# Two and a half more expert tiles held beside the weight ring, with the residual stream spilled to memory

**Trace summary.** The page is one execution under the profiler, slowest core; times in us unless marked ns, Lnnn a source line. Parts: engine busy times, 40 slices in busy tenths (PEclk is TensorE's granted clock), DMA queues, the critical chain, the costliest instruction groups (busy, mean ns, idle before and its releaser), DMA issues.

```text
span 2293.1 us, 30415 instructions
## 1 busy us (share of the span) xinstructions
PE 2032.2 (89%) x11971; PEld 1214.0 (53%) x11972; DVE 786.5 (34%) x1836; ACT 456.6 (20%) x1059; POOL 189.3 (8%) x240
## 2 busy tenths in 40 slices
PE   6999999799977779988977777789999999999998
PEld 4566566444433335757533333344875575775574
DVE  1355574111111116646211111115456312466413
ACT  2142112111111112411211111111223112123112
POOL 1000001111111110000111111111000000000000
PEclk9999999999999999999999999999999999999999
DMA  9235649999999985587999999997342332343230
GB/s 378 110 129 236 257 153 375 424 426 426 427 425 426 426 362 209 220 359 257 424 424 425 424 425 426 425 419 272 132 179 112 112 147 110 147 166 135 93 140 19
DMA packets 63304, 640.95 MB, mean 280 GB/s; under 512 B 15916, under 2 KB 16468, under 8 KB 24288
## 3 DMA queue, kind: packets, MB, share of 16 engines
q1 hardware_dynamic: 42160, 588.39, 62.2%
q0 software_dynamic: 19984, 44.74, 5.5%
q10 hardware_dynamic: 1056, 6.37, 0.7%
HBM read 622.50 MB, written 44.17 MB: 291 GB/s over the span
## 4 chain that ended last, share of the span: by engine, by line
PE 63%; DMA 30%; DVE 4%; ACT 2%; issue 1%; SPq 0%; POOL 0%; DVEq 0%
DMA ring<-in_moe 25%; PE ps L887 11%; PE ps L1065 10%; PE ps L538 8%; PE ps L1079 6%; PE ps L1176 5%; PE ps L526 3%; PE ps L715 3%; DMA ring<-in_denseA 3%; PE ps L1248 2%; PE ps L893 2%; PE ps L1044 2%; PE ps L560 2%; PE ps L791 2%; PE ps L603 1%; DMA ring<-in_denseB 1%
## 5 line engine op out<-in xcount | busy, mean ns | idle before, releaser
L887 PE MATMUL ps<-ring,scr 128*64 128x256 f32 (+1 forms) x4736 | 651.2, 426 | 172.6 <-DMA ring<-in_moe 163.9
L887 PEld LDWEIGHTS ps<-ring,scr 128*64 128x64 f32 x4736 | 327.2, 137 | 471.1 <-DMA ring<-in_moe 229.7
L1884 DVE TENSOR_TENSOR scr<-ps,scr 128x512 f32<-128x512 f32 (+3 forms) x98 | 54.7, 558 | 564.9 <-PE ps L887 475.1
L1065 PE MATMUL ps<-ring,hT 128*128 128x512 f32 (+1 forms) x576 | 242.8, 573 | 0.0
L538 PE MATMUL ps<-ring,hT 128*128 128x512 f32 (+1 forms) x512 | 199.0, 547 | 0.5 <-ACT hT L1567 0.5
L1495 POOL DMA_INDIRECT ys_scratch<-scr,ytab x128 | 124.7, 974 | 810.9 <-DVE scr L2546 777.1
L1721 ACT ACTIVATE scr<-ps 128x512 f32<-128x512 f32 x64 | 38.2, 597 | 747.9 <-PE ps L887 680.9
L2546 DVE COPY scr<-ps 128x1024 f32<-128x1024 f32 x64 | 78.3, 1224 | 269.0 <-PE ps L887 243.4
L1065 PEld LDWEIGHTS ps<-ring,hT 128*128 128x128 f32 x576 | 106.6, 190 | 111.5 <-issue 108.6
L1567 ACT ACTIVATE scr<-ps 128x256 f32<-128x256 f32 (+2 forms) x168 | 71.2, 436 | 403.0 <-PE ps L526 402.9
L1079 PE MATMUL ps<-hT,ring 128*128 128x256 f32 x640 | 146.9, 384 | 0.0
(11 more groups left out here) (340 smaller groups left out, 2037.7 us busy)
## 6 DMA issues: line engine op xcount, KB each, us to landing
ring<-in_moe SPq DMA_DIRECT2D x189, 2048.0 KB, 16.0
ring<-in_denseB SPq DMA_DIRECT2D x48, 2048.0 KB, 7.8
ring<-in_denseA SPq DMA_DIRECT2D x36, 2048.0 KB, 16.1
scr<-ys_scratch POOLq DMA_DIRECT2D x6, 1024.0 KB, 7.5
modB<-mod_scratch POOLq DMA_DIRECT2D x10, 512.0 KB, 11.4
ring<-kv_scratch SPq DMA_DIRECT2D x2, 2048.0 KB, 8.6
tok_scratch<-hb POOLq DMA_DIRECT2D x6, 512.0 KB, 3.0
memT_scratch<-modB ACTq DMA_DIRECT2D x2, 1024.0 KB, 6.7
```

What stands on the lines that cost most here:

```text
L887: last = mm(out, lhs(c)[:, 0:64], w(c)[:, half * q:half * (q + 1)], start=(c == 0), stop=(c == n - 1))
L1065: last = mm(T["open"][:, 0:cols], hT16[:, c, t * P:(t + 1) * P], w[:, c, 0:cols], start=(c == 0), stop=(c == DC - 1))
L1884: return V.tensor_tensor(out, a, b, op)
```

**Starting point.**

| | before |
|---|---|
| median of 3 runs | 2287.87 us (2284.24 to 2293.01) |
| profiled execution | 2293.01 us, span 2293.1 us |
| TensorE matmul busy | 2032.2 us (89%) |
| VectorE / ScalarE busy | 786.5 / 456.6 us |
| DMA, whole span | 640.95 MB, mean 280 GB/s |
| chain that ended last | PE 63%, DMA 30%, of which ring<-in_moe 25% |
| TensorE idle before L887 for ring<-in_moe | 163.9 us |

**Task.**

```
def hier_moe(h, w_rg, b_rg, w_re, b_re, w1, w3, w2):
    ...                                   # route: a group, then 2 of its 8 experts
    xs = h[slot_tok].reshape(n_blocks, MOE_BLOCK, d_)
    def run(args):
        xb, e = args
        return (jax.nn.silu(xb @ w1[e]) * (xb @ w3[e])) @ w2[e]
    ys = lax.map(run, (xs, block_e)).reshape(-1, d_)
    return jnp.zeros_like(h).at[slot_tok].add(ys * slot_gate[:, None])
...
    y = hier_moe(tokens, ...)             # 512 tokens in layer 0, 256 in layer 1
    x = layer_norm(ALPHA * x + g2 * y[:b_ * s_].reshape(b_, s_, d_), ln2_g[l], ln2_b[l])
```

**Modification.** In layer 0, tile 3 gets a home in the four rows of `S`, and the first half of tile 7 one in two rows of `modB`. In layer 1, tile 5 gets a home in two rows of `S` and two of `hb`. `S` is therefore written to memory (`stream_scratch`) by ScalarE's queue when its rows are final, 2 MB in layer 0 and 1 MB in layer 1, and read back by the SyncE queue between the two `MEM_V` tiles; `combine` waits for it. In layer 1 the four gathered blocks go to four other places, so the loads of the `ln2` rows move to after the fourth expert.

```
--- before.py
+++ after.py
@@ -43,9 +43,8 @@
 SLOT_BLOCKS = (8, 4)
 XS_W = tuple(n * P + P for n in SLOT_BLOCKS)
 
-ASIDE = ((), (3, 7, 10))
-
-BLOCK_BUFFERS = (4, 2)
+ASIDE = ((3,), (3, 5, 7, 10))
+HALF_ASIDE = ((7,), ())
 NO_ROW = 4096
 ADA_TILES = 12
 IN2_TILES, OUT2_TILES, MEM_TILES = 12, 4, 5
@@ -225,9 +224,13 @@
     half_tile = TILE // 2
 
     low_mod, low_rows = (v[:, 2:4, :].rearrange("p a b -> p (a b)") for v in (modB, hb))
-    aside = ((),
-             ((S[:, 2:4, :].rearrange("p a b -> p (a b)"), low_rows), (low_mod, hT[:, half_tile:2 * half_tile]),
+    streams = [S[:, a:a + 2, :].rearrange("p a b -> p (a b)") for a in (0, 2)]
+    aside = ((streams,),
+             ((streams[1], low_rows), (streams[0], hb[:, 0:2, :].rearrange("p a b -> p (a b)")),
+              (low_mod, hT[:, half_tile:2 * half_tile]),
               (scr[:, 10400:10400 + half_tile], scr[:, 10400 + half_tile:10400 + 2 * half_tile])))
+    block_rows = ([hb[:, k % 4, :] for k in range(SLOT_BLOCKS[0])],
+                  [scr[:, 4096:5120], modB[:, 1, :], lnB[:, 0, :], lnB[:, 1, :]])
     assert 3 * XS_W[1] <= half_tile and 7168 + 5 * XS_W[1] <= 10400
     keys_new = lnB[:, :, :].rearrange("p a b -> p (a b)")
     memT = Carve(8192)(DC, 256)
@@ -331,12 +334,16 @@
     kv_d = nc.dram_tensor("kv_scratch", (DEPTH, P, TILE), F32, kind="Internal").ap()
     sums_d = nc.dram_tensor("sums_scratch", (DEPTH, 80, P), F32, kind="Internal").ap()
     tok_d = nc.dram_tensor("tok_scratch", (512, D), F32, kind="Internal").ap()
+    stream_d = nc.dram_tensor("stream_scratch", (512, D), F32, kind="Internal").ap()
 
 
     ys_d = nc.dram_tensor("ys_scratch", (2 * 4 * P, D), F32, kind="Internal").ap()
 
 
     aside_in = [[sem(f"aside_in{l}_{j}") for j in ASIDE[l]] for l in range(DEPTH)]
+    half_in = sem("half_in")
+    stream_final, stream_out = sem("stream_final"), sem("stream_out")
+    stream_back = [sem("stream_back0"), sem("stream_back1")]
     ring_full = [sem(f"ring_full{i}") for i in range(RING)]
     acc_full, acc_free = sem("acc_full"), sem("acc_free")
     av_full, av_free = sem("av_full"), sem("av_free")
@@ -851,7 +858,7 @@
                     for i in range(4):
                         c = 4 * j + i
                         last = nc.tensor.transpose(ps[:, bank, i * P:(i + 1) * P],
-                                                   hb[:, k % BLOCK_BUFFERS[l], c * P:(c + 1) * P], ident)
+                                                   block_rows[l][k][:, c * P:(c + 1) * P], ident)
                     last.then_inc(rows_T, 1)
 
             def blocks_taken(n):
@@ -905,6 +912,9 @@
                 q = in_ring(l, at) if type(i) is int else baseM[l] + at - len(ASIDE[l])
                 pe.wait_ge(ring_full[q % RING], i * 48 + 16 * (q // RING + 1))
                 flat = ring[:, q % RING, :, :].rearrange("p c n -> p (c n)")
+                if type(i) is int and at in HALF_ASIDE[l]:
+                    pe.wait_ge(half_in, 16)
+                    return lambda c: (low_mod if c * width < half_tile else flat)[:, c * width:(c + 1) * width]
                 return lambda c: flat[:, c * width:(c + 1) * width]
 
             def flag_of(i, u):
@@ -1340,7 +1350,12 @@
 
             def expert_tile(at):
 
-                dense(lambda i: d["moe"][l][tile_of(*in_order[at])], 1, in_ring(l, at))
+                src, g = d["moe"][l][tile_of(*in_order[at])], in_ring(l, at)
+                if at in HALF_ASIDE[l]:
+                    sp_.dma_start(slot(g)[:, half_tile:2 * half_tile], src[:, half_tile:2 * half_tile]
+                                  ).then_inc(ring_full[g % RING], 16)
+                else:
+                    dense(lambda i: src, 1, g)
 
             if l > 0:
                 sp_.wait_ge(*free_when["turned", l])
@@ -1350,8 +1365,17 @@
             if l > 0:
                 sp_.wait_ge(*free_when["routed", l])
                 sp_.wait_ge(rows_out, 16 * 9)
+                load_aside(2)
+                load_aside(3)
+                sp_.wait_ge(tok_out, 16 * 6)
+                sp_.wait_ge(stream_out, 16 * 6)
                 load_aside(1)
-                load_aside(2)
+            else:
+                sp_.wait_ge(mod_used, 1)
+                sp_.dma_start(low_mod, d["moe"][l][tile_of(*in_order[HALF_ASIDE[l][0]])][:, 0:half_tile]
+                              ).then_inc(half_in, 16)
+                sp_.wait_ge(stream_out, 16 * 4)
+                load_aside(0)
             for at in range(2, 6 * UNROLL - 1):
                 if at not in ASIDE[l]:
                     expert_tile(at)
@@ -1379,7 +1403,11 @@
                         sp_.dma_start(ring[:, in_ring(l, 3 * E + k) % RING, :, :].rearrange("p c n -> p (c n)"),
                                       d["moe"][l][e * 3 + k]).then_inc(o[n], 16)
                 sp_.wait_ge(o["y"], OVERFLOW[l])
-            dense(lambda i: d["denseB"][l][MEM_V[i]], 2, in_ring(l, 3 * E))
+            dense(lambda i: d["denseB"][l][MEM_V[0]], 1, in_ring(l, 3 * E))
+            for a in range(rows_of(l)):
+                sp_.dma_start(S[:, 2 * a:2 * a + 2, :], stream_d[2 * a * P:2 * (a + 1) * P, :].rearrange(
+                    "(t p) n -> p t n", p=P)).then_inc(stream_back[a], 16)
+            dense(lambda i: d["denseB"][l][MEM_V[1]], 1, in_ring(l, 3 * E + 1))
 
             for p in range(2):
                 sp_.wait_ge(comb_in[p], 16 * (1 + 2 * l))
@@ -1476,18 +1504,25 @@
             B0, K0 = blocks_before[l], slot_blocks_before[l]
             def gather(k):
 
-                n = BLOCK_BUFFERS[l]
-                if k >= n:
-                    pool.wait_ge(rows_T, 2 * (K0 + k - n + 1))
-                pool.indirect_dma_start(hb[:, k % n, :], None, tok_d,
+                if k >= 4:
+                    pool.wait_ge(rows_T, 2 * (K0 + k - 4 + 1))
+                pool.indirect_dma_start(block_rows[l][k], None, tok_d,
                                         bass.IndirectOffsetOnAxis(ap=slot_tok[:, k:k + 1], axis=0)
                                         ).then_inc(rows_in[k % 4], 16)
 
-            for k in range(min(6, SLOT_BLOCKS[l])):
+            def norm_rows_in():
+
+                load(lnB[:, 0, :], d["ln2_g"][l:l + 1, :].to_broadcast([P, D]), ln2_in)
+                load(lnB[:, 1, :], d["ln2_b"][l:l + 1, :].to_broadcast([P, D]), ln2_in)
+
+            for k in range(6 if l == 0 else 2):
                 gather(k)
             pool.wait_ge(kv_out, 16 * (2 * l + 1))
-            load(lnB[:, 0, :], d["ln2_g"][l:l + 1, :].to_broadcast([P, D]), ln2_in)
-            load(lnB[:, 1, :], d["ln2_b"][l:l + 1, :].to_broadcast([P, D]), ln2_in)
+            if l == 0:
+                norm_rows_in()
+            else:
+                gather(2)
+                gather(3)
             halves = ys_d.rearrange("r (h n) -> (r h) n", h=2)
 
             def rows_to_tokens(b, y, h, s):
@@ -1507,6 +1542,8 @@
                 if b == UNROLL - 1:
                     pool.wait_ge(rows_T, 2 * (K0 + SLOT_BLOCKS[l]))
                     load(memV.rearrange("p c t -> p (c t)"), memT_d[l], mem_in)
+                    if l > 0:
+                        norm_rows_in()
             for p in range(2):
                 pool.wait_ge(m_yw[p], 32 * ((B0 + E) // 2) + 16)
 
@@ -1668,11 +1705,20 @@
             def keys_out(k):
                 memory_out(keys_new[:, k * 512:(k + 1) * 512], scb(T["sc"]))
 
+            def stream_to_memory(t):
+
+                T["sf"] += 1
+                act.wait_ge(stream_final, T["sf"])
+                act.dma_start(stream_d[t * P:(t + 1) * P, :], S[:, t, :]).then_inc(stream_out, 16)
+
             T["sc"] += attention_units[l]
             for t in range(nt):
                 root_of_row(t)
+                if t > 0:
+                    stream_to_memory(t - 1)
                 for c in (0, 4):
                     copy_turned(hT8[:, c:c + 4, t * P:(t + 1) * P], 4)
+            stream_to_memory(nt - 1)
             keys_out(0)
             keys_out(1)
             act.wait_ge(idx_ready, l + 1)
@@ -2041,6 +2087,7 @@
             step(ts(y0, y0, gates[:, 0, t:t + 1], None, ALU.mult))
             step(stt(y0, y1, gates[:, 1, t:t + 1], y0, ALU.mult, ALU.add))
             step(tt(y0, y0, modB[:, t // 2, :], ALU.mult))
+            dve.wait_ge(stream_back[t // 2], 16 * (l + 1))
             ins = stt(S[:, t, :], S[:, t, :], ALPHA, y0, ALU.mult, ALU.add)
             if t < (4 if l < DEPTH - 1 else NX) - 2:
                 tell(ins, comb_used)
@@ -2325,7 +2372,7 @@
                 tell(V.tensor_copy(mx[:, 1:2], mx[:, 0:1]), tok_ready)
                 if t == nt - 1:
                     tell(V.tensor_copy(mx[:, 1:2], mx[:, 0:1]), mod_used)
-                step(affine(t, lnS[:, 0, :], lnS[:, 1, :]))
+                tell(affine(t, lnS[:, 0, :], lnS[:, 1, :]), stream_final)
                 if t > 0:
                     logits(t - 1)
             logits(nt - 1)
```

**Estimate beforehand.** The prediction took the DMA engines to set the pace while the experts run. Savings of 12.3 us less 2 (layer 0 ring), 1 (layer 1) and 1 (read-backs) gave 8.3 us, so 2279.5 us, between 2271 and 2288.

**After the run.** Run time went up by 0.65%.

The changed kernel takes 2305.45 us (2301.76 to 2307.17), the kernel before beside it 2291.09 us: a ratio of 1.0065, 95% interval 1.0049 to 1.0080, so about 15 us slower. The profiled execution of the changed kernel took 2301.76 us (span 2299.9 us), the shortest of its runs, so its trace shows a smaller loss than the medians.

What follows compares the result with a forecast made beforehand.

Steps and rivals of the forecast that it cites:

- 0.06 for slower: Whole kernel: the chance given to ending slower, beside 0.33 for faster by over 0.5% and 0.61 for within 0.5%.
- 12.3: Both layers' expert streams: us saved if all moved tiles fit, 1.5 x 4.93 in layer 0 plus 4.93 in layer 1.
- A tile moved earlier ends the stream 4.93 us sooner: Expert streams: a 2.10 MB tile at 425 GB/s, moved to where the DMA is not full, saves 4.93 us.
- the pause: Layer 0's experts: tile 3 frees no ring slot, so the DMA may run dry up to 3 us; 2 us taken.
- 0.5 us for each layer: Before the second value tile: the read-back fits but shares room with expert rows combine awaits, costing 0.5 us per layer.
- The way to lose that it named: Read-back delays combine and second value tile by 2 MB per layer, spill delays gathers equally: 20 us against 12.3, near 2296.

**Why the prediction was wrong.**

The prediction was 2279.5 us, with 2271 to 2288 as its range and 0.06 for slower; the kernel takes 2305.45 us, 0.65% more than before. The main cause is that making room for the tiles costs more than the tiles save. Spilling the residual stream and reading it back, with no tile moved, cost 9.4 us (ratio 1.0041); moving layer 1's gathers and ln2 rows out of the way, with no tile moved, cost 8.0 us (1.0035). If the two costs add, that is 17.4 us against a measured loss of 14.9 us (0.65% of 2291), so two and a half tiles in homes outside the ring were worth an estimated 2.5 us, not 12.3. The three intervals are 3 to 4 us wide to either side, so the 2.5 us alone could be anything from a small loss to a gain of about 8 us; the stage times say much the same, with 1.1 us gained in layer 0's expert stream and 1.6 us in layer 1's (472.6 us with the fourth aside tile, 474.2 us with the moves alone).

**"A tile moved earlier ends the stream 4.93 us sooner": wrong.** The step took the average of a long stream for each of its parts. Over 460 us the DMA is full and TensorE has slack, but in the first 50 us TensorE sets the pace: before the change it waited 0.3 us for a tile between 356 and 415 us, of 73.6 us in the whole stream of layer 0. Four full ring slots are as far as the DMA can run ahead, and an aside tile that is used frees no slot. So it pauses: in the changed kernel it moved 357 instead of 418 GB/s from 356 to 400 us, which is 6.3 us of the 7.4 us that one and a half tiles had brought; with the spill and no tile aside it moved 419 GB/s. In the four kernels that hold one and a half tiles aside in layer 0 the stream there was 1.1 to 3.1 us shorter than before; half a tile alone gave 1.1 us. The prediction saw the pause and gave it 2 us.

**"0.5 us for each layer" for the read-back: a term far too small.** The prediction looked at 845 to 855 us, where the DMA moves 99 GB/s, but the read-back is issued at 824.7 us into a DMA that is full until about 844 us, so it pushes back what is behind it; its 2 MB are 4.9 us at 425 GB/s. What it pushed back was a chain: the last expert rows are scattered to memory and combine's reads wait for them. From the last scatter's issue to the reads it took 10.2 us instead of 5.2. Combine of layer 0 came 5.0 us later after the first value product, that of layer 1 1.6 us. TensorE then stood idle for 4.9 us and ran its next eight transposes in 1.94 us instead of 1.06. Putting the read-back behind the scatters, with the spill left in place, made them land in 5.2 us again, but from the reads of the rows to combine it took 8.4 us instead of 5.1.

The Trainium skill, "DMA: Bandwidth & Descriptors", section "Queues, rings and completion order", says that each DMA engine takes turns between the queues that have work for it, a packet at a time. The traces agree in direction: the GpSimd queue's scatters take 5.0 us longer when SyncE's queue has the read-back in it. They land with the end of that queue's loads, within 0.5 us of the second value tile in both kernels, which looks more like waiting for all of them; no run here settles which it is.

**What the prediction left out: layer 1's new places.** It put the move of the gathers and of the ln2 rows at nothing, without a reason. The last two gathers now wait until the keys have left `lnB`, and were issued at 1089.8 and 1091.1 us instead of 1080.3 and 1086.3; TensorE, which before the change had no wait for a tile between 1075 and 1135 us and so set the pace there, waited 1.9 us for them (3.3 us with the moves alone). The 1.05 MB of ln2 rows went from the opening, where a pause was to come, into the stretch where the DMA is full; loading them at 1115 us instead of 1146 us shortened the stream of the changed kernel by 2.6 us. With the moves alone layer 1's stream is 6.4 us longer than before; with the fourth aside tile it is 4.8 us longer.

**The way to lose that it named**, a read-back that holds up combine by a full 2 MB in each layer and a spill that delays the gathers, about 8 us slower in all, came true by half. The read-back held up combine by 5.0 us in layer 0, its full 2 MB, and by 1.6 us in layer 1. The gathers were late in layer 1, but not through the spill: with spill and read-back alone the first gather there came 207.3 us after combine began in layer 0, against 208.1 us before. They were late because their new places still held the keys, and with the moves alone they were late too. The 0.06 for slower was too low: the gain rested on one average, the loss on waits that the trace showed one by one.

What stays open: the stage times of the traces account for about 12 us (6.5 lost from the first value product to the first input product of layer 1, 1.6 before combine in layer 1 and 4.8 in its stream, less 1.1 saved in layer 0's stream), the medians for 15, with 11 to 18 as the interval. The profiled executions themselves differ by 8.8 us only; in the changed kernel's the first narrow product came 3.5 us earlier (352.4 against 355.9 us), a time that lies between 352.4 and 357.4 us in the eight kernels, with kernels that hold one and a half tiles aside in layer 0 at both ends. With layer 1 put back the loss was 1.7 to 2.8 us, so layer 1 costs 12 us by the medians, of which its stages show 6.4. The rest was not traced to a place. The cost of the spill without a read-back was not tried.

**What to carry to other kernels.**

Before pricing a prefetch, look at who waits in the first tens of microseconds of the stream: where the consumer has no wait for data, an earlier tile mostly made the DMA pause at full buffers here, whatever the average said. Price what has to move to make the room, each transfer by the wait that it feeds, and try that alone; here the room cost some 17 us and the tiles gave back an estimated 2 to 3. For a bulk read that is to fill a gap of the DMA, look at when it is issued and what stands around it: here it was issued 20 us before the gap, and small writes that a chain waits for landed 5 us later.

**What the runs showed of the hardware.**

After 4.9 us without work TensorE's granted clock was 0.50, the level of 1.2 GHz, from 866.4 to 869.0 us, and 1.00, that of 2.4 GHz, from 870 us on. The kernel before, without the pause, had 1.00 throughout. Windows of the kernel before, and of the changed one:

```profile
866.00:876.00 10.00, 10.00 (x31) 4.98 (x31) 7.30 (x11) 4.24 (x11) 0.53 (x1) 1.00 0.99 422
```

```profile
866.40:869.00 2.60, 2.59 (x9) 2.08 (x10) 2.53 (x3) 1.40 (x5) 0.00 (x0) 0.50 0.95 406
870.00:876.00 6.00, 6.00 (x15) 2.66 (x14) 3.67 (x7) 0.80 (x4) 0.54 (x1) 1.00 1.00 427
```

So the wait cost more than itself: the first input product of layer 1 came 35.0 us after the first value product (840.69 to 875.70 us), against 28.5 us before (845.29 to 873.75 us), 6.5 us for a wait of 4.9.

The lower level also comes without the change: the first 32 narrow products of layer 1 ran at a mean clock of 0.68 and took 5.33 us in the changed kernel, and 5.36 us with half of tile 7 alone, where layer 1 is as before; at 1.00 they took 3.67 us in the kernel before and with layer 1's moves alone. That is a difference of 1.7 us that the comparison of single traces has to allow for: with half of tile 7 alone the stream of layer 1 was 1.8 us longer than before though nothing in it had changed.

The two queues of the experts' end show what a bulk read does to small scatters: from the last scatter's issue to the reads that wait for it took 5.2 us without the read-back ahead of them and 10.2 us with 2 MB of it in layer 0, and 4.3 and 7.1 us with 1 MB in layer 1.
